# Projection products placed at least two groups in a row in the list that merges them with the mixer chains

**Profiler page.** How to read it: one execution, slowest core, us unless ns; L and a number is a source line. 1 busy time by engine, 2 the same in 40 slices (tenths; PEclk the granted TensorE clock), 3 DMA queues, 4 the chain that set the end, 5 groups by cost and what they waited for, 6 DMA issues and landing times.

```text
span 1327.0 us, 24240 instructions
## 1 busy us (share of the span) xinstructions
PE 1204.8 (91%) x10200; PEld 912.4 (69%) x10200; DVE 556.6 (42%) x858; ACT 426.5 (32%) x862; POOL 309.7 (23%) x291
## 2 busy tenths in 40 slices
PE   4798999999998998999988997779799899998996
PEld 4476876667686664454764453678699788788996
DVE  4345388774534223333754332664411600154114
ACT  5423001232411135664335564223300611254003
POOL 1241111333211111120220000546744023500220
PEclk9799999999999999999998999879899999999998
DMA  6111000111000000010110001322522012200113
GB/s 193 39 32 25 21 15 26 26 31 40 21 22 18 25 18 17 17 29 4 33 33 1 1 0 48 97 65 81 190 65 80 0 33 64 64 1 1 33 33 127
DMA packets 71723, 55.37 MB, mean 42 GB/s; under 512 B 2944, under 2 KB 67520, under 8 KB 71616
## 3 DMA queue, kind: packets, MB, share of 16 engines
q1 hardware_dynamic: 71616, 53.83, 13.5%
HBM read 49.63 MB, written 4.19 MB: 41 GB/s over the span
## 4 chain that ended last, share of the span: by engine, by line
PE 66%; DVE 14%; ACT 13%; issue 3%; POOL 2%; DMA 1%; DVEq 0%; ACTq 0%; SPq 0%; POOLq 0%
PE bank L843 12%; PE bank L856 10%; PE bank L845 9%; PE bank L844 9%; ACT B L1153 4%; PE bank L1097 4%; PE bank L1099 4%; PE bank L1098 4%; DVE A L1449 3%; ACT A L1153 2%; PE bank L1036 2%; DVE yT L1452 2%; PE bank L1067 2%; PE bank L1047 2%; DVE B L1452 2%
## 5 line engine op out<-in xcount | busy, mean ns | idle before, releaser
L843 PE MATMUL bank<-act_hi,whi 128*128 128x512 f32 (+1 forms) x752 | 319.4, 425 | 10.0 <-POOL wlo L793 8.3
L845 PE MATMUL bank<-act_hi,wlo 128*128 128x512 f32 (+1 forms) x752 | 287.5, 382 | 0.0
L844 PE MATMUL bank<-act_lo,whi 128*128 128x512 f32 (+1 forms) x752 | 287.4, 382 | 0.0
L792 POOL TENSOR_SCALAR whi<-wraw 128x512 fp32r<-128x512 f32 x94 | 71.3, 758 | 708.2 <-PE bank L845 673.6
L843 PEld LDWEIGHTS bank<-act_hi,whi 128*128 128x128 f32 x752 | 145.1, 193 | 70.6 <-issue 34.8
L845 PEld LDWEIGHTS bank<-act_hi,wlo 128*128 128x128 f32 x752 | 145.4, 193 | 29.2
L844 PEld LDWEIGHTS bank<-act_lo,whi 128*128 128x128 f32 x752 | 146.4, 195 | 20.5 <-issue 1.9
L856 PEld LDWEIGHTS bank<-A 64*64 64x64 f32 x3712 | 120.7, 139 | 50.2 <-issue 24.9
L1097 PE MATMUL bank<-vhi,act_hi 128*128 128x256 f32 x512 | 146.2, 286 | 8.3 <-DVE x L1786 3.0
L856 PE MATMUL bank<-A 64*64 64x64 f32 x3712 | 133.1, 225 | 19.9 <-DVE A L1596 13.3
L1098 PE MATMUL bank<-vlo,act_hi 128*128 128x256 f32 x512 | 145.0, 283 | 0.0
(11 more groups left out here) (156 smaller groups left out, 1407.5 us busy)
## 6 DMA issues: line engine op xcount, KB each, us to landing
wraw<-in_w_in SPq DMA_DIRECT2D x62, 256.0 KB, 2.9
A<-in_x SPq DMA_DIRECT2D x8, 512.0 KB, 3.7
vraw<-in_w_out SPq DMA_DIRECT2D x16, 256.0 KB, 2.8
x<-in_x SPq DMA_DIRECT2D x8, 512.0 KB, 7.0
wraw<-in_wq SPq DMA_DIRECT2D x16, 256.0 KB, 2.7
vraw<-in_wo SPq DMA_DIRECT2D x16, 256.0 KB, 2.7
out<-yT SPq DMA_DIRECT2D x8, 512.0 KB, 2.6
B<-in_wk SPq DMA_DIRECT2D x8, 256.0 KB, 2.8
```

What stands on the lines that cost most here:

```text
L792: done(pool, nc.gpsimd.tensor_scalar(hi, raw_view[slot], 1.0, 1.0, ALU.mult, ALU.mult), "w_hi")
L843: mm(bank, wh, act_hi[:, k, cols], start=k == 0, stop=False)
L844: mm(bank, wh, act_lo[:, k, cols], start=False, stop=False)
L845: ins = mm(bank, wl, act_hi[:, k, cols], start=False, stop=k == KT - 1)
```

**Starting point.**

| what | value |
|---|---|
| time, median of 3 runs | 1332.89 us (1331.8 to 1333.66) |
| span of the profiled execution | 1327.0 us |
| TensorE matmul busy | 1204.8 us (91%) |
| TensorE weight load busy | 912.4 us (69%) |
| VectorE, ScalarE, GpSimd busy | 556.6, 426.5, 309.7 us |
| TensorE busy in 300 to 400 us, in 700 to 800 us | 97.08 us, 90.98 us |
| TensorE busy in 800 to 900 us, mean granted clock | 76.39 us, 0.85 |

**Reference program.**

```python
h = rms_norm(x, norm_mix[l])
p = h @ w_in[l]                                  # 1024 -> 3904 columns
p_a, p_b, p_c, p_d = jnp.split(p, splits, axis=-1)
y_a = rwkv7_mixer(...)           # delta-rule recurrence over time
y_b = conformer_conv_mixer(...)  # depthwise convolution of width 31
y_c = hgrn2_mixer(...)           # gated linear recurrence, chunks of 64
y_d = stick_breaking_mixer(...)  # causal attention, blocks of 128 queries
y = jnp.concatenate([y_a, y_b, y_c, y_d], axis=-1)
x = x + y @ w_out[l]
hx = rms_norm(x, norm_xattn[l]); mn = rms_norm(mem, norm_mem[l])
x = x + memory_cross_attention(hx, mn, wq, wk, wv, wo)
return rms_norm(x, norm_final)
```

**Modification.** The block that places one piece (and after the last of a half the stage that reads its bank) becomes a function, and the list calls it PIECES_TOGETHER times in a row instead of once. PIECES_TOGETHER is 2; a second piece is left out only where the tile has no more. Before the pair nothing else changes: when a piece is called for, which tile comes next, HOLD and the modelled costs are as they were.

```diff
+PIECES_TOGETHER = 2
...
+    def put_piece():
+        nonlocal supplied, small
+        kind, h, k = pieces.pop(0)
+        waits = needs[kind] if k == 0 else []
+        if k == h == 0:
+            done["weights"] = supplied = max(supplied, tile_over[-2]) + SUPPLY
+            waits = waits + ["weights"]
+        put(("piece",) + kind + (h, k), [("P", 0.32 if kind[0] in ("mk", "mv") else 0.64)], waits)
+        small = max(0.0, small - SMALL_PER_PIECE)
+        if k == KT - 1:
...
+            put(("proj",) + kind + (h,), parts, [("piece",) + kind + (h, k)])
+            if not pieces:
+                tile_over.append(free["P"])
...
         else:
-            kind, h, k = pieces.pop(0)
-            waits = needs[kind] if k == 0 else []
...
-                if not pieces:
-                    tile_over.append(free["P"])
+            for _ in range(PIECES_TOGETHER):
+                if pieces:
+                    put_piece()
     return order
```

More of the change, by code:

```diff
@@ L267, in put @@
         free.update(after)
+    def put_piece():
[8 more added lines that the diff above has]
+        if k == KT - 1:
+            g, what = kind[0], kind[-1]
+            if what == "gate" or (g, what) == ("h", "q"):
+                parts = [("AS", 0.6), ("D", 0.7)]
+            elif (g, what) == ("h", "f"):
+                parts = [("AS", 1.7)]
+            elif (g, what) == ("cv", "glu"):
+                parts = [("AS", 0.6)]
+            elif g in ("rw", "xw"):
+                parts = [("A", 0.6)] + [("D", 1.9)] * h
+            elif (g, what) == ("cv", "val"):
+                parts = [("D", 0.7)]
+            else:
+                parts = [("A", 0.6)]
+            put(("proj",) + kind + (h,), parts, [("piece",) + kind + (h, k)])
+            if not pieces:
+                tile_over.append(free["P"])
     chains, pieces = [list(rec), list(conv), list(stick)], [(("xw",), 1, k) for k in range(KT)]
```

**After the run.** Run time went up by 7.7%.

The changed kernel takes 1429.95 us (median, 1428.17 to 1431.29), the kernel before 1332.35 us beside it; the recorded ratio is 1.0775, 95% interval 1.0719 to 1.0831 (the two medians alone divide to 1.073; the percentages below are recorded ratios).

A forecast was written before the change was run, and what follows sets the result against it. The prediction took TensorE to set the pace in the mixer stage. From 1333 us it took off 15 us for fewer runs of groups and added 9 us of new holes: 1327 us, range 1311 to 1347.

The forecast's parts named there:

- The saving: Mixer stage, TensorE: about 220 runs of groups become 150, 70 fewer at 0.21 us each, 15 us saved.
- the price of the filler: 700 to 800 us: a third of 27 us of groups is missing as filler, so 9 us of new holes.
- worst case: 700 to 800 us: all 27 us of filler turn into TensorE waits for ScalarE and VectorE, giving 1345 us.
- The rival in the prediction: Groups spent before the second half's serial chunk steps and last attention blocks: 27 us of waits, 1345 us; slower overall 0.38.

**Why the prediction was wrong.**

**The cause.** The change made the kernel 97.6 us slower (1332.35 to 1429.95 us), since the groups of three 128x512 matmuls are the filler for the waits of the chains of mixer stages, and a wait or a small block of matmuls wants one group, not two. The second one doubles the rate at which filler is spent, and new tiles come only when earlier chain stages end: the list has 32 groups left for the serial chunk steps of the second RWKV pair and the stages that close it, where it had 59, and the trace has no group at all from 520 to 600 and from 740 to 860 us. TensorE's idle time grew by 68 us and its busy time by 34, for the same matmuls. The size comes from the doubled rate together with a table, HOLD, which says what is kept back for later and was fitted to single groups: with a table searched anew for pairs the loss shrank from 7.75% to 1.41%. The sign comes from the grain, as far as the runs show: with the groups of the old list merely moved together, at the old rate of spending, the kernel took 1361.07 us (groups pulled up) and 1337.65 us (groups put off) against 1328.1. The traces show why. In them a hop of a chunk step from TensorE to ScalarE and back takes 0.70 us with no group in it, 1.16 with one and 1.86 with two, so two hops with one group each take 2.32 us and a full and a bare one 2.56.

**The saving fits what was measured.** A run of groups is a row of them with no other work between. The prediction took 0.21 us for each run and 70 runs fewer between 180 and 820 us, 15 us. The list has 134 runs fewer in all, 28 us by that price. No kernel measured the saving by itself, but two agree with it: with 48 runs fewer, since small matmuls no longer asked for groups, the kernel was 6 us faster where 7 were expected, and with 113 fewer (groups put off) TensorE was busy for 15 us less. The saving did not decide the outcome.

**The step that failed is the price of the filler.** It was put at 9 us, as a third of the 27 us of groups that stand between 700 and 800 us, with 27 us as its worst case. The measured holes are 68 us, over seven times the estimate and over twice the worst case, and the busy time, for which the price had nothing, grew by 34 us. Three things were wrong in it:

- It looked for the loss where the groups of the old list end. But the supply is gated all along the list by the chains' stages, so it ran short early and often: TensorE had no group from 298 to 320 us, with a wait of 11.6 us close behind, none from 435 to 474 us, and none from 520 us on for 80 us. Chain work was also left over behind the last group, with 14 us more idle time there.
- It counted only groups that would be missing late, and not that the second group of a pair covers nothing in the hop where it stands and can leave another one bare. This loss needs no faster spending: with each lone group put off to the next one, TensorE was idle for 25 us more than before.
- It left the granted clock out, without a reason. The page before shows 0.85 in the stretch from 800 to 900 us, where TensorE was busy for 76.39 us, so the tie between holes and clock could be read there. In the kernel after the clock is 0.51 from 520 to 540 us, and the mean of the attention's first product (L1034 below) rose from 536 to 669 ns, of its sums with a triangle of ones (L1045) from 535 to 675 ns; these two alone are 26 us of the busy time by the records, which overlap a little. The two rows of the kernel after:

```profile
L1045 PE MATMUL bank<-B,fcst 128*128 128x512 f32 (+3 forms) x96 | 56.1, 675 | 10.6 <-DVE B L1450 10.6
...
L1034 PE MATMUL bank<-B 64*128 64x512 f32 (+3 forms) x96 | 54.6, 669 | 18.7 <-ACT B L1151 10.0 <-DVE B L1763 7.5 <-ACT B L1191 1.1
```

The Trainium skill, "TensorE: Matmul & The Clock Gate", Part 1: The HAM clock gate, says that "the default state is throttled, and activity releases the throttle". The traces agree: the low clocks stand where TensorE had holes (0.51 with 3.5 us of them in 20), and 32 us of small matmuls without a group, which kept it busy for 31.74 us, had 1.00. Not every hole was followed by the lower clock: from 760 to 780 us, with 2.2 us of them, it was 1.00.

**The rival in the prediction had the right mechanism for a part.** Filler spent before the serial steps of the second half and the last attention blocks was named as the strongest way to be slower, at 1345 us. It was capped at the filler of a single stretch of 100 us and had no term for the clock, and so was 85 us short.

**What stays open.** How the busy time's 34 us divide between the clock and other effects was not tried by itself, nor how the size divides between the doubled rate and the old table. Another table might bring pairs level with single groups or ahead of them; nothing shows that 1345.59 us is the best. One hole has a cause of its own: 14.1 us at 838 us, while ScalarE waited 8.9 us for a load that the kernel before waited for too, at the price of 7.0 us on TensorE.

**What to carry to other kernels.**

Filler work that hides the hops of serial chains has a grain and a budget: before making its pieces coarser to save a fixed cost for each, compare a piece with the length of one hop, and count how many pieces each later stage will have left. If the order comes from a list builder with its own clocks, ask those clocks first: here they ended 114 us later than before, and with 0.21 us off for each change saved they gave the sign of every run and its size within 12 us. A table fitted to one rule of the list has to be fitted again before another rule is judged, but a rule that still loses with its own table is the worse one in what was tried.

**What the runs showed of the hardware.**

A TensorE that did nothing but 64x64 and attention matmuls with waits of 0.4 to 1.6 us between them had a clock of 0.51 from 520 to 540 us, while one that did 1042 matmuls in 32 us without a group or a wait to speak of, in the kernel where small matmuls ask for no group, had 1.00. Short holes, not small matmuls, went with the lower clock, though not all of them: from 760 to 780 us TensorE was idle for 2.2 us and the clock was 1.00. And going from another kind of matmul to a group of three 128x512 products and back costs 0.21 us on TensorE even without any wait (the first two products start 0.34 us apart instead of 0.23, and what follows starts 0.33 us after the last one instead of 0.23), less than half of which (12 us over 134 runs, 0.09 us each) shows in the busy times of the groups' first matmuls.
